# A decoder layer on eight cores: five weight blocks held in the first pass, a fourth slot of normalized activations, blocks taken in pairs, and the last down-projections together

**Profile.** The page is one execution under the profiler, slowest core; times in us unless marked ns, Lnnn a source line. Parts: engine busy times, 40 slices in busy tenths (PEclk is TensorE's granted clock), DMA queues, the critical chain, the costliest instruction groups (busy, mean ns, idle before and its releaser), DMA issues.

```text
span 1936.8 us, 26481 instructions; the slowest of 8 cores (1859.0 to 1936.8 us)
## 1 busy us (share of the span) xinstructions
PE 1818.2 (94%) x8362; PEld 783.0 (40%) x8362; DVE 1036.3 (54%) x1676; ACT 769.5 (40%) x1337; POOL 202.4 (10%) x384
## 2 busy tenths in 40 slices
PE   4899999999999999999999999999899899998996
PEld 1345444443444444444343444333343233443442
DVE  2264544375434243754667556677545766644446
ACT  4232332156320100544555434466443646533333
POOL 0021211000001010000000000000101010110210
PEclk9999999999999999999999999999999999998998
DMA  8189899424543233255422344533566255563952
GB/s 214 33 146 186 161 200 194 80 47 106 144 84 53 46 58 52 43 104 115 71 43 36 76 99 97 123 52 51 82 136 148 41 104 111 84 140 74 147 91 98
DMA packets 102173, 192.12 MB, mean 99 GB/s; under 512 B 26512, under 2 KB 51472, under 8 KB 100880
## 3 DMA queue, kind: packets, MB, share of 16 engines
q0 software_dynamic: 54720, 116.09, 38.9%
q1 hardware_dynamic: 47312, 74.26, 12.5%
HBM read 287.24 MB, written 19.14 MB: 158 GB/s over the span
## 4 chain that ended last, share of the span: by engine, by line
PE 84%; DMA 5%; ACT 4%; DVE 4%; issue 2%; SPq 0%; DVEq 0%; ACTq 0%; POOL 0%; POOLq 0%
PE ps L416 84%; ACT arena L420 4%; DVE arena L424 2%; DVE arena L434 2%; DMA arena<-wd 1%; DMA arena<-x 1%; DMA arena<-w_mqT 1%; DMA arena<-w_mkv 1%; DMA arena<-vo_s 0%; ACT L420 0%; DMA arena<-wo_s 0%; SPq L448 0%; DMA arena<-win_s 0%; ACTq L223 0%; POOL arena L448 0%
## 5 line engine op out<-in xcount | busy, mean ns | idle before, releaser
L416 PE MATMUL ps<-arena 128*128 128x512 bf16 (+5 forms) x8362 | 1818.2, 378 | 105.6 <-DVE arena L424 39.1
L416 PEld LDWEIGHTS ps<-arena 128*128 128x128 bf16 (+1 forms) x8362 | 783.0, 98 | 1140.4 <-issue 320.2
L420 ACT ACTIVATE arena<-ps 128x512 bf16<-128x512 f32 (+2 forms) x677 | 374.0, 583 | 872.8 <-PE ps L416 842.0
L424 DVE TENSOR_TENSOR arena<-ps,arena 128x512 bf16<-128x512 f32 (+1 forms) x440 | 303.5, 691 | 624.4 <-PE ps L416 341.2
L434 DVE SCALAR_TENSOR_TENSOR arena<-ps,arena 128x512 f32<-128x512 f32 (+1 forms) x454 | 307.3, 690 | 160.5 <-PE ps L416 139.1
L420 ACT ACTIVATE arena<-arena 128x512 f32<-128x512 f32 (+2 forms) x505 | 302.4, 625 | 145.0 <-PE ps L416 50.9
L424 DVE TENSOR_TENSOR arena<-arena 128x512 f32<-128x512 f32 (+8 forms) x456 | 261.1, 615 | 34.6 <-ACT arena L420 30.1
L448 POOL DMA_DIRECT2D arena<-wgu x130 | 69.0, 532 | 1097.5 <-PE ps L416 1055.2
L434 DVE SCALAR_TENSOR_TENSOR arena<-arena 128x512 bf16<-128x512 f32 (+2 forms) x236 | 161.6, 728 | 32.1 <-ACT arena L420 30.4
L448 POOL DMA_DIRECT2D arena<-wd x192 | 102.2, 534 | 527.4 <-PE ps L416 526.9
L440 ACT CAST arena<-ps 128x256 bf16<-128x256 f32 (+1 forms) x94 | 44.2, 476 | 86.6 <-PE ps L416 83.2
(11 more groups left out here) (15 smaller groups left out, 17.3 us busy)
## 6 DMA issues: line engine op xcount, KB each, us to landing
arena<-wgu POOLq DMA_DIRECT2D x130, 512.0 KB, 5.4
arena<-wd POOLq DMA_DIRECT2D x192, 160.0 KB, 3.8
arena<-win_s SPq DMA_DIRECT2D x46, 256.0 KB, 4.0
arena<-x SPq DMA_DIRECT2D x16, 512.0 KB, 5.3
arena<-x SPq DMA_DIRECT2D x8, 1024.0 KB, 16.4
arena<-wo_s SPq DMA_DIRECT2D x24, 256.0 KB, 3.1
arena<-xk_s SPq DMA_DIRECT2D x24, 256.0 KB, 3.4
arena<-vo_s SPq DMA_DIRECT2D x24, 256.0 KB, 3.4
```

The lines of the kernel that those rows point to most:

```text
L416: S.add("pe", lambda e: e.matmul(out, lhsT=lhsT, rhs=rhs, start=start, stop=stop), reads, writes, cost=c)
L420: S.add("act", lambda e: e.activation(out=out, in_=in_, func=func, **kw), reads, writes, cost=0.17 + cols(out) * 0.00085, table=table)
L424: S.add(eng, lambda e: e.tensor_tensor(out=out, in0=in0, in1=in1, op=op), reads, writes, cost=c)
```

**Timings so far.**

| | before |
|---|---|
| runs, us | 1935.36, 1943.72, 2131.23 |
| profiled execution, us | 1938.41 |
| its span on the slowest core (7), us | 1936.8 |
| spans of the even cores, us | 1859.0 to 1863.4 |
| spans of the odd cores, us | 1932.2 to 1936.8 |
| TensorE busy on core 7, us | 1818.2 (94%) |
| VectorE, ScalarE busy, us | 1036.3, 769.5 |
| loads of a ScalarE table | 37, 47.5 us in all |
| bytes moved by DMA, mean | 192.12 MB, 99 GB/s |

**Reference program.**

```python
h = h + 0.5 * swiglu(rmsnorm(h, ffn1_norm), ffn1_w_gate, ffn1_w_up, ffn1_w_down)
z = rmsnorm(h, mix_norm) @ w_in                  # -> c_q, c_kv, k_rope, z_pool
a = mla_group(c_q, c_kv, k_rope, positions, ...) # causal attention, 4 heads, latent keys and values
p = pool_group(z_pool, pool_w, pool_scale)       # trailing means over 2, 4, 8, 16 tokens
h = h + concat([a, p]) @ w_out
h = h + memory_cross_attention(rmsnorm(h, xattn_norm), rmsnorm(mem, mem_norm), ...)
h = h + 0.5 * swiglu(rmsnorm(h, ffn2_norm), ffn2_w_gate, ffn2_w_up, ffn2_w_down)
out = rmsnorm(h, final_norm)

def swiglu(x, w_gate, w_up, w_down):
    return (silu(x @ w_gate) * (x @ w_up)) @ w_down
```

**Change tried.**

- In the first step (FFN 1, tiles 0, 1 and 2, first five blocks) all five blocks of gate and up weights are resident (`WGX` has a second extra place at the start), and all five units of a tile are done before the next tile; before, it was two blocks over the three tiles, then two, then one. The blocks are therefore given back only after the last tile.
- In that step Silu is made of Exp, Ln and Exp (`viaexp`), as in other steps already.
- The odd cores get a fourth slot of normalized activations, in memory that later holds the keys and values of tiles 5 to 7; tile 3 uses it, and the slots of the later tiles are dealt out anew.
- On the odd cores the first pass of FFN 1 on tiles 3 to 5 and on 6 and 7 takes blocks in pairs: two blocks on a tile, then on the next tile.
- In the very last step (last two blocks of FFN 2) the down matmuls of all tiles come after the units of all tiles.
- The cost model starts with other times at which engines and DMA come free.

```diff
 STEPS = {
-    False: _steps((0, (0, 1, 2), ALL, False), (0, (3, 4), ALL, True),
+    False: _steps((0, (0, 1, 2), (0,), True), (0, (0, 1, 2), (1, 2, 3, 4), False), (0, (3, 4), ALL, True),
...
-    True: _steps((0, (0, 1, 2), ALL, False), (0, (3, 4, 5), ALL, False), (0, (6, 7), ALL, True),
+    True: _steps((0, (0, 1, 2), (0,), True), (0, (0, 1, 2), (1, 2, 3, 4), False), (0, (3, 4, 5), ALL, False), (0, (6, 7), ALL, True),
...
-    True: [(0, 0, 0), (0, 1, 1), (0, 2, 2), (0, 3, 0), (0, 4, 1), (0, 5, 2), (0, 6, 0), (0, 7, 1), (1, 5, 0), (1, 6, 1), (1, 7, 0)],
+    True: [(0, 0, 0), (0, 1, 1), (0, 2, 2), (0, 3, 3), (0, 4, 0), (0, 5, 2), (0, 6, 1), (0, 7, 0), (1, 5, 1), (1, 6, 0), (1, 7, 1)],
...
-        self.dma_free = 0.0
+        self.dma_free = 6.0
...
-    XN = [reg(XNO + 8 * K * i, 8 * K, BF16).rearrange("p (c t) -> p c t", c=8) for i in range(3)]
+    XN = [[reg(XNO + (8 * i + c) * K, K, BF16) for c in range(8)] for i in range(3)]
...
+    if late:
+        spare = [o + t * K for o in kvo for t in (5, 6, 7)][:8]
+        XN.append([reg(o, K, BF16) for o in spare])
+        BXN.append([sbuf(("xn", 3, c), o, K) for c, o in enumerate(spare)])
...
-    WGX = {3: tile(("wgx", 0), AW, 4 * K, BF16)}
-    WGX.update({4 + i: tile(("wgx", i), AW + 4 * K * i, 4 * K, BF16) for i in range(nx)})
+    WGX = {3 + i: tile(("wgx", i), AW + 4 * K * i, 4 * K, BF16) for i in range(2)}
+    WGX.update({5 + i: tile(("wgx", i), AW + 4 * K * i, 4 * K, BF16) for i in range(nx)})
...
-        u_free.extend([1, 2, 3])
+        u_free.extend([1, 2, 3, 4])
...
-            if sl != 3:
+            if sl not in (3, 4):
                 u_free.append(sl)
...
-            group = 2 if si == 0 else 1
+            group = f1 - f0 if si == 0 else (2 if late and j == 0 and which == 0 else 1)
...
-                for m in range(8):
-                    yield from down(i, m, WL[m // 4][0][:, (m % 4) * 256:(m % 4 + 1) * 256], WL[m // 4][1])
-                if last[which, t] == si:
-                    setf(("ffn", which, t))
+                if i == nt - 1 or si < len(steps) - 1:
+                    for k in range(0 if si == len(steps) - 1 else i, i + 1):
+                        for m in range(8):
+                            yield from down(k, m, WL[m // 4][0][:, (m % 4) * 256:(m % 4 + 1) * 256], WL[m // 4][1])
+                        if last[which, tiles[k]] == si:
+                            setf(("ffn", which, tiles[k]))
...
-        dma("sp", MEMF, dr["memT"], [], [BMEMF], "memf")
+        dma("sp", MEMF, dr["memT"], [WGX[4][1]], [BMEMF], "memf")
...
-            u_free.extend(range(4, 4 + nx))
+            u_free.extend(range(5, 5 + nx))
...
+    S.free.update({"pe": 10.0, "act": 9.5, "dve": 10.8, "pool": 11.6} if late else {"pe": 5.0, "act": 6.0, "dve": 4.2, "pool": 4.2})
```

More of the change, by code:

```diff
@@ L642, in norms_g @@
             srcs, sb = hsrc(t)
-            yield from norm_g(srcs, sb, 512, C_FFN2 if which else C_FFN1, D, [XN[i][:, c, :] for c in range(8)], BXN[i])
+            yield from norm_g(srcs, sb, 512, C_FFN2 if which else C_FFN1, D, XN[i], BXN[i])
             setf(("xn", which, t))
@@ L698, in unit @@
             for kc in range(8):
-                mm(ps[:, bg, :], wg[:, 0, kc, :], xn[:, kc, :], kc == 0, kc == 7, [wb, bxn[kc]], [BPS[bg]])
+                mm(ps[:, bg, :], wg[:, 0, kc, :], xn[kc], kc == 0, kc == 7, [wb, bxn[kc]], [BPS[bg]])
             bu = yield from pa.get()
             for kc in range(8):
-                mm(ps[:, bu, :], wg[:, 1, kc, :], xn[:, kc, :], kc == 0, kc == 7, [wb, bxn[kc]], [BPS[bu]])
+                mm(ps[:, bu, :], wg[:, 1, kc, :], xn[kc], kc == 0, kc == 7, [wb, bxn[kc]], [BPS[bu]])
             q = cnt["sg"] % 2
```

**Estimate beforehand.** TensorE was taken to bound the odd cores nearly everywhere, except the first step, handovers and end. 13 - 4 + 5 + 1 = 15 us off some 1939 gave 1924 us, 8 times in 10 between 1907 and 1940.

**After the run.** New time over old: 0.9961, so close to no change.

The changed kernel takes 1931.49 us (median of 20 runs, 1927.9 at the least), the kernel before 1939.68 us (20 runs). The ratio is 0.9961, with a 95% interval of [0.9951, 0.9972]: 0.0039 x 1938 = 7.6 us faster, half of the 15 us forecast, and inside the forecast range of 1907 to 1940. In some executions the cores of a die show a lower clock and the time is 2000 us and more; the ratios here leave those executions out, and so do the two times given for the experiment with the first step in pairs.

A forecast was written before the change was run, and what follows sets the result against it.

The forecast's parts named there:

- 13 won in the first step: First step: with five units on tile 0 first, 13 of 20 us of norm waits and reduced-clock matmuls go.
- 4 lost behind it: After the first step: the ring, refilled only after the whole step, meets other weight transfers on busy DMA; 4 us lost.
- 5 won at the handovers between groups of tiles: Handovers between tile groups: tiles 3 and 6 are normalized beforehand, so waits go; perhaps 5 us over two handovers.
- 1 won at the end: Kernel end: the wait of 1.55 us goes, but tile 6's final norm starts later; 1 us won.
- wait of 3.21 us at the first handover: Handovers: this wait and some short ones beside it go with tiles 3 and 6 normalized beforehand; within the 5 us.
- one wait of 1.55 us: Kernel end: this wait goes, set against the later final norm of tile 6; 1 us won together.

**Why the prediction was right in direction and too large.**

The forecast was 15 us saved: 13 won in the first step, 4 lost behind it, 5 won at the handovers between groups of tiles, 1 won at the end. The measured gain is 7.6 us. The term that failed is the handovers, and there it is the sign: TensorE's lost time from 300 to 850 us (time passed, less the matmuls started, each at its full-clock pitch; mean of the odd cores) rose from 16.0 to 23.7 us, where 5 us were to be won.

**Main cause: the fourth slot of normalized activations, with the tiles dealt out to it, costs about 9 us instead of winning any.** With three slots dealt out as before and everything else as changed, the kernel took 1921.25 us, ratio to the kernel before 0.9916 [0.9898, 0.9934], where the changed kernel has 0.9961 [0.9951, 0.9972]. The lost time from 300 to 850 us is then 11.3 us. Without the slot the forecast of 1924 us would have been met. The forecast said that tiles 3 and 6 are normalized beforehand, so that TensorE's waits at the handover go. It counted what a norm leaves behind at its old place and not what it meets at its new one:

- Near 316 us the norm of tile 3 stands in TensorE's order while that tile's input is still arriving. The load is issued at 307.07 us, ScalarE's squares wait for it until 315.92 us, and TensorE waits 2.88 us for them. (The wait depends on when the load lands: it is 2.1 to 2.9 us on the four odd cores, and 0.90 us on this core in a kernel that differs only in its last downs.) With three slots TensorE runs from 299.80 us for 96.64 us without a wait.
- Near 486 us the norm of tile 6 waits for its input in the same way, and TensorE for 3.08 us. The net loss there is small, since with three slots TensorE waits at that place for another transfer, 1.4 to 3.7 us on the odd cores.
- At the second handover a norm's Ln and Exp are interleaved with two Silus: four table loads of 1.28 us within 7.0 us. The squares of the next norm stand behind them, and TensorE waits 3.19 us for these; later waits of 1.41 and 1.73 us follow. TensorE loses 10.5 us from 750 to 850 us; with three slots it is 3.6, before the change 4.3. The Trainium skill, "ScalarE: Activation LUTs", section "Rules for kernel authors", says to finish the functions of one table set before going to the next. What this stretch shows is narrower: the loads cost TensorE time because it needs a result that stands behind them on ScalarE. With three slots no Silu stands between Ln and Exp there, two loads do instead of four, and the squares stand ahead of the second; and where that kernel does have four loads in a row, at 464.57 us, TensorE doesn't wait.

That the slot with its dealing is the cause is shown. That the order on ScalarE, and the table loads in it, is the mechanism at the second handover rests on these rows, and on a pair of kernels without any Silu, in which four and three slots lose the same there (8.3 and 8.5 us). That pair doesn't settle it: the longer chain that replaces Silu makes three slots lose 4.9 us more there, other stretches moved by more, and as a whole the kernel with four slots was then the faster one, by 6.6 us. So the slot costs in this order of instructions, and not in every one. That another dealing of the tiles to four slots, or another order of the norms, would turn the slot into a gain wasn't tried.

**The wait of 3.21 us at the first handover did go, but by the pairs and not by the slot.** With three slots and the pairs kept it is gone; with three slots and no pairs a wait of 3.22 us is back, and 12.1 us are lost from 350 to 750 us instead of 7.7. In the total the pairs are worth 2 us, which the intervals don't resolve. The forecast named the pairs nowhere. Four slots without pairs wasn't run, so whether the slot alone would have removed this wait stays open.

**The first step came out right by luck, with two errors that cancelled.** Forecast: 13 won and 4 given back, 9 net. TensorE's loss in the first 100 us fell from 42.9 to 34.1 us, 8.8 us. With the first step in pairs of blocks again and all else as changed, it was 43.0 us and the kernel took 1941.91 and 1941.33 us: five units on a tile before the next are what wins. The residence of the five blocks, which this order needs, and the spared table loads win nothing without it. The 4 us behind the step never came: the ring's refill was thought to leave only after the whole step, but it left at 76.68 us, some 14 us ahead of the last multiplies, since each refill waits only for the last unit on its own block. From 100 to 300 us 4.2 us were lost, against 6.3 before, a difference within the spread of the cores.

**The end was undersized.** Forecast 1 us; with the downs of the last step tile by tile again the ratio was 0.9985 [0.9969, 1.0002], which is 4.6 us. This interval and that of the changed kernel just touch, but TensorE's lost time behind 1850 us says the same: 24.3 us in that kernel, 19.0 in the changed one. The forecast counted one wait of 1.55 us and set the later norm of tile 6 against it. In fact several waits went (2.21, 0.55 and 1.55 us are back in that run), and TensorE runs its last 128 matmuls up to the last down in one piece.

With what was measured the sum is about 9 (first step) - 9 (slot) + 2 (pairs) + 5 (end) = 7 us, against 7.6 measured. The first step's 9 us are lost time of TensorE; by its two times the kernel with the first step in pairs was 10 us slower than the changed one. The kernel with neither slot nor pairs agrees: ratio 0.9927 [0.9903, 0.9951], 14 us, is the first step and the end together. The cost model's new start times were not undone by themselves.

**What to carry to other kernels.**

In this kernel, work done earlier was free only where its inputs had landed by then and nothing that another engine needed soon stood behind it; so count the wait that a move takes away and the one that it brings. When a change has several parts, undo each by itself: here one part of four took back more than half of what the others won. At a start bound by arriving data, order the units so that each landed tile is used by all resident weights before the next tile is wanted.

**What the runs showed of the hardware.**

A part of the first step's gain is clock, not waiting. On core 7, before and after:

```profile
25.00:100.00 75.00, 63.86 (x250) 25.30 (x250) 23.09 (x34) 25.54 (x39) 1.59 (x3) 0.91 0.40 88
25.00:100.00 75.00, 70.17 (x306) 30.00 (x306) 40.74 (x64) 40.34 (x72) 6.88 (x13) 0.95 0.56 111
```

The 56 more matmuls are worth 56 x 0.216 = 12.1 us, and 6.3 us of that is less idle time. From 25 to 50 us the granted clock was 1.00, the upper level (2.4 GHz) all the time, where it had been 0.86: 0.14 x 25 = 3.5 us. The rest, some 2 us, isn't assigned. With the first step in pairs, shorter waits than before left the clock at 0.86 from 25 to 100 us, and the saved waiting was lost again: beside that kernel, 54 more matmuls (11.7 us) are 3.3 us less idle time and some 7 us of clock (0.14 x 25 + 0.07 x 50).

- Changing between Silu and Ln or Exp cost 1.28 us of ScalarE each time with no gap behind it, even four times in a row. It cost TensorE nothing where nothing that TensorE needed stood behind the loads.
- The slowest of the four odd cores, which run the same program, sets the time. In the profiled execution core 5 ended 9 us after the other three; it had lost 37.1 us by 100 us where they had lost 32.0 to 34.8, and 234.1 us at the end against 224.6 to 225.4.
